# Attention sums copied out of their bank and squared in place, and the weight split moved behind the next attention block

## What was changed

A differential group's bank is copied to SBUF by ScalarE and then squared in place; VectorE sums the squares out of the bank, and its sum, no longer the normalisation, lets the next group's values in. The normalisation reads the copy. The split in unit n is now the one that unit n+1 needs, behind the unit's first attention slot; in the 16 units with attention it no longer stands at the unit's end, unit 15 excepted. Unit 7 keeps its split at the projection. Three semaphores of the lambda become two (not shown).

```diff
@@ TensorE, values
-                    if b % 4 == 0 and g >= 1:
+                    if b % 4 == 0 and 1 <= g <= NG[l] // 2:
+                        pe.wait_ge(*o_summed.at(l, g))
+                    elif b % 4 == 0 and g >= 1:
                         pe.wait_ge(*o_norm.at(l, g))
@@ ScalarE, attention
-                        nc.scalar.activation(on, PS[:, 4, :], ACT.Square).then_inc(o_square.sem, 1)
+                        nc.scalar.activation(on, PS[:, 4, :], ACT.Copy)
+                        nc.scalar.activation(PS[:, 4, :], PS[:, 4, :], ACT.Square).then_inc(o_square.sem, 1)
@@ VectorE, probabilities
                         nc.vector.tensor_tensor(on.rearrange("p (a b) -> p a b", a=4),
-                                                PS[:, 4, :].rearrange("p (a b) -> p a b", a=4),
+                                                on.rearrange("p (a b) -> p a b", a=4),
                                                 orstd.unsqueeze(2).broadcast_to([128, 4, 128]), ALU.mult)\
                             .then_inc(o_norm.sem, 1)
@@ VectorE, attention
-                        if g >= 1:
-                            t_o = [u["t"] for u in tr if u["kind"] == "o" and u["g"] == g - 1][0]
-                            dve.wait_ge(*tr_made.at(l, t_o + 1))
                         dve.wait_ge(*o_square.at(l, g + 1))
-                        step(nc.vector.reduce_sum(oss, on.rearrange("p (a b) -> p a b", a=4), axis=AX.X))
+                        nc.vector.reduce_sum(oss, PS[:, 4, :].rearrange("p (a b) -> p a b", a=4), axis=AX.X)\
+                            .then_inc(o_summed.sem, 1)
+                        dve.wait_ge(*o_summed.at(l, g + 1))
                         nc.vector.tensor_scalar(oms, oss, 1.0 / 128, EPS, ALU.mult, ALU.add).then_inc(o_mean.sem, 1)
@@ VectorE, the merge
+                def unit_low(n):
+
+                    if n >= 0 and n != SPLIT - 1:
+                        low(l, NW + n + 2)
+
                 for u in MERGE[l]:
...
                     events = unit_events(u)
+                    first_att = events.index(("att", u["att"][0])) if u["att"] else None
...
                         if what == "att":
                             attention(arg)
+                            if e == first_att:
+                                unit_low(n - 1)
...
-                    if n != SPLIT - 1:
-                        low(l, NW + n + 2)
+                    if n >= HALF - 1:
+                        unit_low(n)
```

More of the change, by code:

```diff
@@ L538, in build @@
         pool_step = counter("pool_step")
-        lam_prod = signal("lam_prod", 1, 1)
         lam_exp = signal("lam_exp", 1, 1)
-        lam_ready = signal("lam_ready", 1, 1)
+        lam_step = signal("lam_step", 2, 2)
         pooled = signal("pooled", 4, 4)
@@ L559, in build @@
         o_square = signal("o_square", *[n // 2 for n in NG])
+        o_summed = signal("o_summed", *[n // 2 for n in NG])
         o_mean = signal("o_mean", *[n // 2 for n in NG])
@@ L1791, in _ @@
                     high(l, 1)
-                act.wait_ge(*lam_prod.at(l, 1))
+                act.wait_ge(*lam_step.at(l, 1))
                 nc.scalar.activation(lam[:, 2:4], lam[:, 0:2], ACT.Exp).then_inc(lam_exp.sem, 1)
@@ L1838, in attention @@
                             act.wait_ge(*tr_made.at(l, u["t"] + 1))
-                            act.wait_ge(*lam_ready.at(l, 1))
+                            act.wait_ge(*lam_step.at(l, 2))
                             nc.scalar.activation(region["dq"][:, :, s * T + qt * 128:s * T + (qt + 1) * 128],
@@ L2358, in _ @@
                 step(nc.vector.tensor_tensor(lt, lp[:, :, 0, :], lp[:, :, 1, :], ALU.mult))
-                nc.vector.reduce_sum(lam[:, 0:2], lt, axis=AX.X).then_inc(lam_prod.sem, 1)
+                nc.vector.reduce_sum(lam[:, 0:2], lt, axis=AX.X).then_inc(lam_step.sem, 1)
                 dve.wait_ge(*lam_exp.at(l, 1))
@@ L2363, in _ @@
                 nc.vector.tensor_scalar(subg, par[:, P_SUBG:P_SUBG + 1], 1.0 - lam_init, None, ALU.mult)\
-                    .then_inc(lam_ready.sem, 1)
+                    .then_inc(lam_step.sem, 1)
                 dve.wait_ge(consts_loaded, 48)
```

## What the kernel has to compute

```python
def diff_attend(q, k, v, lam, lam_init, g):
    s = jnp.einsum('bqhmd,bkhmd->bhmqk', q, k).astype(jnp.float32) * (DIFF_DH ** -0.5)
    p = jax.nn.softmax(s, axis=-1)
    a = (p[:, :, 0] - lam * p[:, :, 1]).astype(v.dtype)
    o = jnp.einsum('bhqk,bkhe->bqhe', a, v)
    o = rmsnorm(o, g) * (1.0 - lam_init)
    return o.reshape(o.shape[0], o.shape[1], BRANCH_W)

def merge(branches, gates, w_br, w_out):
    br = jnp.stack(branches, axis=2)
    proj = jnp.einsum('btie,ied->btid', br, w_br)
    gsig = jax.nn.sigmoid(gates.reshape(B, T, N_BRANCH, D_MODEL))
    return jnp.sum(gsig * proj, axis=2) @ w_out
```

## Where the time went without the edit

| what | us |
|---|---|
| median of three runs | 1977.36 (1974.78 to 1977.93) |
| the profiled execution, its time and its span | 1978.29, 1976.5 |
| TensorE matmuls busy | 1832.7 (93%) |
| VectorE busy | 810.1 (41%) |
| ScalarE busy | 444.9 (23%) |
| mean granted clock of TensorE | 0.985 |
| splits on VectorE (L2154), 148 | 185.7, 1.2 each |
| squares of a group (L1848), 6, first and last start | 287.4 and 1348.9 |
| one sum of a group's squares (L2493) | 0.68 |

### Its profile

How to read it: one execution, slowest core, us unless ns; L and a number is a source line. 1 busy time by engine, 2 the same in 40 slices (tenths; PEclk the granted TensorE clock), 3 DMA queues, 4 the chain that set the end, 5 groups by cost and what they waited for, 6 DMA issues and landing times. The chain is left out here.

```text
span 1976.5 us, 26737 instructions
## 1 busy us (share of the span) xinstructions
PE 1832.7 (93%) x11180; PEld 1095.9 (55%) x11180; DVE 810.1 (41%) x1222; ACT 444.9 (23%) x780; POOL 119.0 (6%) x137
## 2 busy tenths in 40 slices
PE   7999999999999999999898899999999988888787
PEld 5888766677888433333323488877996222222222
DVE  2676655665854322222211468667655010101001
ACT  3322243443222200000000342345443000000000
POOL 1080000000000100000000034000000000000000
PEclk8999999999999999999999899999999999999999
DMA  9635411113747999999999766643578999999997
GB/s 329 228 100 172 142 54 65 54 65 107 255 154 280 356 423 427 428 426 428 428 429 426 271 210 224 208 155 107 175 278 345 395 428 428 428 428 428 428 427 309
DMA packets 88713, 565.73 MB, mean 286 GB/s; under 512 B 9672, under 2 KB 9824, under 8 KB 64160
## 3 DMA queue, kind: packets, MB, share of 16 engines
q1 hardware_dynamic: 87552, 557.73, 71.8%
q0 software_dynamic: 512, 4.40, 0.5%
q10 hardware_dynamic: 544, 2.10, 0.3%
HBM read 563.11 MB, written 1.07 MB: 285 GB/s over the span
## 5 line engine op out<-in xcount | busy, mean ns | idle before, releaser
L1022 PE MATMUL PS<-hTr,wr 128*128 128x512 f32 (+1 forms) x2688 | 519.8, 349 | 4.3 <-DVE hTr L2257 3.2
L1022 PEld LDWEIGHTS PS<-hTr,wr 128*128 128x128 f32 x2688 | 429.2, 191 | 71.6 <-issue 11.2
L1592 PE MATMUL PS<-arena 128*32 128x512 f32 x1536 | 290.1, 608 | 50.2 <-DMA e_wr<-in_moe_w 23.5
L2154 DVE TENSOR_TENSOR wr<-ring_par,wr 128x1024 fp32r<-128x1024 f32 x148 | 185.7, 1255 | 145.2 <-ACT wr L1689 144.7
L1689 ACT ACTIVATE wr<-ring_par 128x1024 fp32r<-128x1024 f32 x148 | 156.4, 1057 | 274.0 <-PE PS L1022 269.5
L1592 PEld LDWEIGHTS PS<-arena 128*32 128x32 f32 x1536 | 82.9, 112 | 243.4 <-issue 238.8
L1022 PE MATMUL PS<-wr,hTr 128*128 128x512 f32 x816 | 188.6, 391 | 0.0
L2688 DVE TENSOR_TENSOR x_work<-x_work,PS 128x512 f32<-128x512 f32 x72 | 45.7, 682 | 332.9 <-PE PS L1022 332.9
L1022 PEld LDWEIGHTS PS<-wr,hTr 128*128 128x128 f32 x816 | 151.9, 188 | 33.2 <-DVE wr L2154 1.1
L1592 PE MATMUL PS<-e_h,arena 128*32 128x512 f32 x736 | 123.2, 603 | 15.2 <-DMA e_h<-in_moe_w 13.4
L1592 PE MATMUL PS<-e_wr,arena 128*32 128x512 f32 x416 | 133.6, 616 | 0.4 <-PE PS L1592 0.4
(11 more groups left out here) (240 smaller groups left out, 1913.4 us busy)
## 6 DMA issues: line engine op xcount, KB each, us to landing
arena<-in_moe_w SPq DMA_DIRECT2D x73, 2048.0 KB, 17.3
e_h<-in_moe_w SPq DMA_DIRECT2D x47, 2048.0 KB, 20.2
ring_par<-in_w_in SPq DMA_DIRECT2D x136, 512.0 KB, 3.7
e_wr<-in_moe_w SPq DMA_DIRECT2D x25, 2048.0 KB, 21.7
ring_par<-in_w_mod SPq DMA_DIRECT2D x92, 512.0 KB, 4.4
ring_par<-in_moe_w SPq DMA_DIRECT2D x10, 2048.0 KB, 23.2
ring_par<-in_w_br SPq DMA_DIRECT2D x64, 256.0 KB, 3.7
arena<-in_moe_w SPq DMA_DIRECT2D x32, 512.0 KB, 7.4
```

The source lines that it names most:

```text
L1022: return nc.tensor.matmul(o, a, b, start=first, stop=last)
L1592: ins = nc.tensor.matmul(PS[r:r + CAP, bank + h, :], src[:, k, r:r + CAP], espace[p][:, kk * D + h * 512:kk * D + (h + 1) * 512], start=(k ...
L2154: nc.vector.tensor_tensor(wr[:, j % 2, 1, :], ring[:, slot, :], wr[:, j % 2, 0, :].bitcast(f32), ALU.subtract).then_inc(w_lo.sem, 1)
```

## Expected

The prediction took TensorE, busy nearly throughout both merge stages, to set the pace. Stalls of 14 us less 3 to 4 us of removed waits made the kernel some 10 to 11 us slower: 1988 us, range 1981 to 1994.

## On the chip

The kernel now needs 0.9% more time.

The changed kernel takes 1994.36 us (median of 6 runs, 1991.37 to 2000.31), against 1977.2 us before (6 runs, 1974.78 to 1977.93): a ratio of 1.009, 95% interval 1.008 to 1.010, so some 17 us slower. The profiled execution took 1992.56 us, with a span of 1990.8.

What follows compares the result with a forecast made beforehand.

Steps and rivals of the forecast that it cites:

- The eight stalls: Layer 1's attention: TensorE waits for the moved split behind eight units, 0.7 to 2.7 us each, together 14 us.
- Layer 0 free of loss: Layer 0's units have two or three attention blocks, so the moved split still ends well ahead of the next gates.
- Less 3 to 4 us: Both merge stages: releasing the bank after the sum alone gives back 3 to 4 of TensorE's 4.4 us of waits.
- a stall priced at its own length: Layer 1's attention: the eight stalls entered the sum as 14 us, with no TensorE slack to hide them.
- The expert stage passes it on: After the merge: the expert stage starts later and passes on the slowdown of some 10 to 11 us.

## Afterwards

### Why the forecast of a slower kernel was right, and its size too small

**The main cause.** The move of the split to just ahead of its use makes the kernel slower. In layer 1 ten of the sixteen units of the merge that carry attention have a single slot (piece) of it, and it is the last thing that the unit does. The split of the weights that the next unit's gate matmuls need now stands behind that slot on VectorE, and TensorE waits for it eight times, 15.2 us together; after four of the eight stalls TensorE runs at half its clock for a short while, which takes 6 to 7 us more. With the split's move alone the kernel took 1992.74 us (ratio 1.0074, interval 1.0058 to 1.0091); with the whole change but layer 1's splits where they had been, 1978.03 us (1.0003, interval 0.9994 to 1.0013).

**The eight stalls: right.** The forecast took them from the order of VectorE's work in the units with one slot, about 14 us: 1.3, 0.7, 2.7, 1.3, and four of about 2. The trace has 1.87, 0.93, 2.79, 1.67, 1.91, 1.91, 1.92 and 2.18 us, at the same eight places, 15.2 in all. VectorE does its list in order: at the end of unit 9 the split starts at 1376.53 us, as the copy of the slot's turned probabilities before it ends, though its input had been there since unit 8 (1365.73). The Trainium skill says in "TensorE: Matmul & The Clock Gate" (Architectural detail) that ScalarE and VectorE take their queues strictly first in, first out; this trace agrees, in that at none of the eight places does the split of 1.22 us pass the work that stands ahead of it. Two of the four stalls of about 2 us came out so by luck: the forecast read them all from the end of unit 9, where bias sum, maximum and copy stand ahead of the split. Behind unit 12 only the copy is left there (stall 1.92 us); unit 14's slot has no work left at all, and its split waits for the sums behind the unit's own projection (2.18 us).

**Layer 0 free of loss: right.** There a second half of the gates and a projection stand between the first slot and the next unit's gates. With the split moved in layer 0 only and the rest of the change in place, the kernel took 1978.03 us, not measurably more than before.

**"Less 3 to 4 us" for the sums: wrong in its reason.** The forecast took TensorE's waits for the normalised sums, 4.4 us over the span, as a gain once the bank comes free earlier. With the new sums and every split where it had been, the kernel took 1978.35 us, ratio 1.0009 (0.9999 to 1.0018): nothing came of it. Over the span TensorE's waits at its next step, the turn of the next block's probabilities, grew from 1.6 to 6.5 us. In layer 1 TensorE no longer waits 1.2 and 1.8 us ahead of a block's values, and then waits 1.7 us at the turn, because those probabilities stand behind the normalisation on VectorE's list as before. The wait had two ends on the same engine, and only one was removed. In the changed kernel the other waits did sink, from 5.4 to 1.7 us, but they sink to 1.2 us with the moved split alone: TensorE's stalls swallow them. So that term came out about right in size by luck.

**The step that failed: a stall priced at its own length.** The forecast's sum, 14 us of stalls less 3 to 4 us of waits, put nothing for the matmuls behind a stall. Stalls less swallowed waits make 11.5 us in the trace, close to the 10 to 11 forecast. The remaining 6.7 us was no part of the sum: the same 870 matmuls took 121.04 us instead of 114.29, because the granted clock fell from 2.4 to 1.2 GHz after four of the stalls (0.95 on average over the stretch). A stall of 2.79 us was followed by 12 gates in 2.03 us instead of 1.67, and four scores in 2.08 instead of 1.13. With the stalls filled by matmuls whose results are thrown away, the clock stayed at 1.00 throughout that stretch, and the kernel took 1988.16 us, which is where the forecast of 1988 stood. The Trainium skill, "TensorE: Matmul & The Clock Gate" (HAM oscillation), describes this: idle time between bursts of matmuls can put the array back to half its clock, so that the next burst is slow too. The trace agrees for four stalls of eight, though the page's example has longer waits than the 1.9 to 2.8 us of these four.

**"The expert stage passes it on": right.** The forecast had the later stages start later and take as long. From the first unit without attention in layer 1 to the end, both kernels take 563 us.

### What to carry to other kernels

Before a piece of work is moved to a later place on one engine's list, look for the shortest case of the schedule (here the units with a single slot): what the piece then stands behind, and whether its reader comes right after. A wait that is taken away from one instruction is a gain only if the next instruction of that engine does not wait for the same source; follow the releaser's own list one step further before counting it (here 4.4 us of waits went and 4.9 us came at the next step). And price a new stall of TensorE at more than its length where it is followed by dense matmuls: here 15.2 us of stalls came with 6.7 us of slower matmuls.

### What the runs showed of the hardware

- Stalls of 1.9 to 2.8 us, amid matmuls that had run at full clock, were followed by half the granted clock for a while. It did not follow each one: after the stall of 1.87 us behind unit 1 the clock stayed up in the changed kernel, and fell in the kernel with the split alone, where the same 12 gates took 2.51 us instead of 1.69. In that kernel it stayed up after a longer stall, of 2.30 us. Why it falls after some and not after others no run shows.
- The clock fell after the stall, not in it: behind the stall that ends at 1408.24 us in the changed kernel, the 12 gates still take 1.69 us, and the 16 matmuls behind them 1.98 us instead of 1.09.
- The changed kernel's six runs lie between 1991.37 and 2000.31 us, the 19 of before within 4.9 us. That fits a cost that differs between executions: the longest of the six has the lowest mean granted clock (0.979), the two shortest have the highest (0.983 and 0.984).
- Extra matmuls whose results are thrown away made the changed kernel faster by 6 us (1988.16 against 1994.36), for they stood where TensorE would have been idle.
- A square of 128x512 floats within one PSUM bank took 592 ns on ScalarE, as the copy from that bank to SBUF did (598 ns).
